# Four gates ahead in the merge, another order of the first head's jobs, and the final norm one tile behind, in an encoder block on eight cores

## The chip, the cores and the metric

The kernel runs on the eight cores of one Trainium2 chip. Each core has one element of the batch (2048 tokens of 1024 channels) and the same weights; the cores exchange nothing. The time is that of the slowest core, in device microseconds, the median of the runs shown. TensorE is PE, ScalarE ACT, VectorE DVE, GpSimd POOL, SyncE SP.

## The reference

One layer of an encoder: a half-step SwiGLU, an RMSNorm, three mixers side by side (neighbourhood attention, differential attention with a position bias, cross-attention into 256 memory tokens), each with its own projection, merged by sigmoid gates, an output projection, a second half-step SwiGLU and a final RMSNorm. Cut to what the change touches:

```python
h = rmsnorm(x, mix_norm)
proj = h @ w_in                       # queries, keys, values of the mixers
o_diff = differential_attention(dq[0], dq[1], dk[0], dk[1], dv, lam, slopes)   # 4 heads
y_diff = o_diff @ w_br_diff
g = sigmoid(h @ w_gate + b_gate).reshape(b, s, 3, d_model)
merged = g[:, :, 0] * y_na + g[:, :, 1] * y_diff + g[:, :, 2] * y_mem
x = x + merged @ w_out
x = x + 0.5 * swiglu(rmsnorm(x, ffn2_norm), ffn2_w_gate, ffn2_w_up, ffn2_w_down)
return rmsnorm(x, final_norm)
```

## The kernel before

The residual x (16 tiles of 128 tokens) and the transposed normed activations hT stay in the on-chip memory for the whole kernel. Each engine runs one program written out by hand, and the engines meet at semaphores alone: a wait names a count, and everything behind a wait on the same engine is held by it. The stages follow each other on PE: first SwiGLU (`pe_ffn`), keys and values of the memory, memory attention and its merge, neighbourhood attention and its merge, differential attention and its merge, output projection, second SwiGLU. PSUM has eight banks of 128x512 f32; bk(0) to bk(2) are single banks (B in the profile), bk(3) to bk(6) the two pairs (P), bk(7) the last (B again).

**Merge** (`pe_merge`, L762; `act_merge`, L794; `dve_merge`), once for each branch b. 32 units, each 128 output channels by 512 tokens. On PE a unit is a gate (8 matmuls, L770) and a branch projection (4 matmuls, L781). ACT takes the sigmoid of the gate (L799), DVE multiplies the branch by it (L807) and, for b above 0, adds it to the merged sum (L810). Gates lie in three banks in turn, 3 to 5, branches in banks 0 to 2. PE does three gates, then `last_turn` (the transposes of the attention's last block, whose copy the branches wait for), then branch i and gate i + 3 in turn; the last three branches have no gate between them. POOL loads the weights (`pool_merge`, L757 and L760), two chunks ahead, by counts of gates and branches done. In the third merge the last turn is `job_t(16)` (L1235), which waits for the last block of the differential attention: DVE's chain `block_end` (L1312 to L1323), two small functions of ACT, and L1327; DVE's copy of the turned block is L1333.

**First head** (`first_head`, L1144, in `pe_df`; `dve_df`). Before the loop over 256 units (score tiles of 128 keys by 512 queries by two maps) PE computes the first head's keys (4 jobs, L1136), values (4 jobs of 32 matmuls of 128 columns, L1141) and first query block (L1132), in banks `FIRST`, and DVE copies them out (keys L1284 and L1285, values L1288, queries L1294 and L1301). Each copy counts d_free. A unit of the loop is two scores (L1181, L1185 to L1187), ACT's exponential over a pair of banks (L1274), eight value matmuls into banks 0 to 2 (L1197), and pieces of the next blocks' jobs in bank 7. Scores 0 and 1 go ahead of the loop, into the pairs of banks 3 to 6.

**Output and final norm** (`pe_out` L1388, `dve_out`, `act_final` L1370, `dve_final` L1379). The last group of the second SwiGLU's down projection makes a tile of x by two times six matmuls (L494) in banks 4 and 5; DVE adds each to x (L547). ACT squares and sums the finished tile (L1375) and takes the inverse root by Ln and Exp (L286, L288). DVE multiplies the tile by the root and the gain (L1384), for tile t - 3 behind the additions of tile t, and for tiles 13 to 15 at the end; SP stores each tile (L1514) through four buffers.

Of the kernel before, what the change touches and what calls it, by code (L numbers as in the profile page):

```python
# [13 lines left out]
NT = 16  # L14
# [23 lines left out]
    + ["lam", "lamx", "wo_p", "wo_x"]  # L38
# [104 lines left out]
def build_nc():  # L143
# [63 lines left out]
    rsm = stat[:, 40:42]  # L207
    tmps = [stat[:, 48 + 4 * i:52 + 4 * i] for i in range(4)]
# [64 lines left out]
    with contextlib.ExitStack() as es:  # L273
# [248 lines left out]
        def dve_ffn(e, s):  # L522
            for gi in range(4):
# [17 lines left out]
                for t in range(NT):  # L541
# [9 lines left out]
                    if s == 2 and gi == 3 and t >= 3:  # L551
                        dve_final(e, t - 3)
# [209 lines left out]
        def pe_merge(e, b, last_turn, ready, count):  # L762
            def gate(i):
# [3 lines left out]
                if i >= 3:  # L767
                    e.wait_ge(sm["g_sig"], 32 * b + i - 2)
                for k in range(KD):
                    ins = e.matmul(bk(3 + i % 3), lhsT=wgts[b][sl][:, k, :], rhs=hT[:, k, n * 512:(n + 1) * 512],  # L770
                                   start=(k == 0), stop=(k == KD - 1))
# [13 lines left out]
            for i in range(3):  # L785
                gate(i)
            last_turn()
            e.wait_ge(sm[ready], count)
            for i in range(32):
                branch(i)  # L790
                if i + 3 < 32:
                    gate(i + 3)

        def act_merge(e, b):  # L794
            for i in range(32):
# [3 lines left out]
                e.activation(out=sigs[b][i % 2], in_=bk(3 + i % 3), func=AF.Sigmoid, bias=par[:, bcol:bcol + 1]  # L799
# [273 lines left out]
        FIRST = [6, 7, 5, 3, 4, 6, 7, 5, 3]  # L1073
# [56 lines left out]
        def pe_df(e):  # L1130
# [13 lines left out]
            def first_head():  # L1144
                e.wait_ge(sm["wsl0"], wsl_due[8])
                for n in range(4):
                    if n == 2:
                        e.wait_ge(sm["g_sig"], 64)
                    for k in range(KD):
                        ins = k_mm(bk(FIRST[n]), 0, n, k)  # L1150
                    ins.then_inc(sm["d_job"], 1)
                for g in range(4):
                    for tt in range(4):
                        for k in range(KD):
                            ins = v_mm(bk(FIRST[4 + g]), 0, g, tt, k)
                            if g and tt == 0 and k == 0:
                                ins._wait_ge(sm["d_free"], g)
                    ins.then_inc(sm["d_job"], 1)
                for k in range(KD):
                    ins = q_mm(bk(FIRST[8]), 0, k)  # L1160
                    if k == 0:
                        ins._wait_ge(sm["d_free"], 4)
# [89 lines left out]
            first_head()  # L1252
            scores(0)
            scores(1)
            for U in range(256):
# [25 lines left out]
        def dve_df(e):  # L1281
# [60 lines left out]
            e.wait_ge(sm["d_zero"], 5)  # L1342
            for n in range(4):
# [220 lines left out]
```

## Time and profile before

| | us |
|---|---|
| median of 3 runs (lowest, highest) | 1839.29 (1838.84, 1840.04) |
| the profiled execution, its own time | 1838.65 |
| its span, slowest core (core 0) | 1837.1 |
| spans of the other cores | 1832.3 to 1835.9 |
| PE busy, share of the span | 1786.2, 97% |
| DVE busy | 794.4, 43% |
| ACT busy | 716.4, 39% |
| POOL busy | 137.4, 7% |

A busy PE is not PE at its full rate: the ends of matmuls are modelled, so the rate is read from the distance between starts. The mean granted clock of the eight cores is 0.995 to 0.997. The rest is read in order of time: "[2.20 <-DVE R L1327]" behind a row says that the engine stood idle for 2.20 us before it, until that line's instruction on DVE had ended.

### The profile page before, as it was taken

How to read it: one execution, taken by the hardware profiler on the slowest of the kernel's cores; microseconds unless marked ns; L12 is line 12 of the kernel's file. 1: busy time of each engine (PE TensorE's matmuls, PEld its weight loads, DVE VectorE, ACT ScalarE, POOL GpSimd, SP SyncE). 2: the span in 40 equal slices, each digit the busy share in tenths (PEclk: the TensorE clock that was granted, in tenths of full speed). 3: DMA queues.
4: the chain of work that ended last, by engine and by line, in shares of the span. 5: the costliest groups of instructions: out<-in, count | busy, mean ns of one | idle time of the engine just before them, and what ended most of it. 6: DMA issues, size and time to landing. Idle time of an engine off the chain costs nothing.

```text
span 1837.1 us, 29117 instructions; the slowest of 8 cores (1832.3 to 1837.1 us)
## 1 busy us (share of the span) xinstructions
PE 1786.2 (97%) x11814; PEld 927.3 (50%) x11814; DVE 794.4 (43%) x1321; ACT 716.4 (39%) x998; POOL 137.4 (7%) x164
## 2 busy tenths in 40 slices
PE   7999999999999999999999999999999999999997
PEld 4444444444554455544577777654454444444443
DVE  3243332422743256655444544545552333314228
ACT  5610111021843266642387887852461101110125
POOL 1010000000011110025000000002100100000000
PEclk9999999999999999999999999999999999999999
DMA  9570413413042333055010101016620704134004
GB/s 176 141 92 1 56 25 46 58 23 35 12 53 24 46 36 53 2 52 49 9 19 2 19 2 19 2 11 85 72 41 7 92 0 52 29 47 58 1 1 184
DMA packets 128720, 79.53 MB, mean 43 GB/s; under 512 B 68880, under 2 KB 116400, under 8 KB 128592
## 3 DMA queue, kind: packets, MB, share of 16 engines
q0 software_dynamic: 123184, 59.03, 26.6%
q1 hardware_dynamic: 5408, 18.64, 3.1%
q8 instruction: 99, 1.62, 0.4%
q14 instruction: 29, 0.24, 0.0%
HBM read 128.28 MB, written 8.39 MB: 74 GB/s over the span
## 4 chain that ended last, share of the span: by engine, by line
PE 91%; ACT 4%; DVE 2%; DMA 1%; issue 1%; POOL 0%; DVEq 0%; SPq 0%; ACTq 0%; POOLq 0%
PE P L494 17%; PE B L440 16%; PE P L770 9%; PE P L456 8%; PE B L456 8%; PE B L1197 5%; PE B L781 4%; PE P L1181 4%; PE B L919 3%; PE P L1401 2%; ACT R L1274 2%; PE B L915 2%; PE B L1132 2%; PE B L655 2%; PE B L952 1%; PE B L1141 1%
## 5 line engine op out<-in xcount | busy, mean ns | idle before, releaser
L507 ACT ACTIVATE R<-B 128x512 f32<-128x512 f32 x176 | 105.0, 597 | 699.0 <-PE B L440 698.9
L440 PE MATMUL B<-hT,R 128*128 128x512 bf16 x1408 | 332.3, 379 | 2.5 <-DMA R<-ffn_w_gate 1.6
L494 PE MATMUL P<-R 128*128 128x512 bf16 x1408 | 313.0, 379 | 1.1 <-DVE xs L547 0.3
L1274 ACT ACTIVATE R<-P 128x1024 bf16<-128x1024 f32 x256 | 253.5, 1023 | 74.6 <-PE P L1181 38.1
L547 DVE SCALAR_TENSOR_TENSOR xs<-P,xs 128x512 f32<-128x512 f32 x256 | 176.8, 691 | 112.9 <-PE P L494 112.2
L440 PEld LDWEIGHTS B<-hT,R 128*128 128x128 bf16 x1408 | 137.1, 98 | 167.7 <-issue 4.4
L494 PEld LDWEIGHTS P<-R 128*128 128x128 bf16 x1408 | 132.1, 97 | 175.5 <-issue 28.9
L770 PE MATMUL P<-hT,R 128*128 128x512 bf16 x768 | 182.5, 382 | 0.0
L531 DVE TENSOR_TENSOR R<-B,R 128x512 bf16<-128x512 f32 x88 | 60.8, 691 | 245.4 <-PE B L456 238.0
L456 PE MATMUL B<-hT,R 128*128 128x512 bf16 x704 | 166.3, 379 | 0.1
L456 PE MATMUL P<-hT,R 128*128 128x512 bf16 x704 | 166.3, 379 | 0.0
L531 DVE TENSOR_TENSOR R<-P,R 128x512 bf16<-128x512 f32 x88 | 60.8, 691 | 236.4 <-PE P L456 224.3
L1197 PEld LDWEIGHTS B<-R 128*128 128x128 bf16 x2048 | 134.4, 98 | 52.1 <-DVE R L1308 1.6
L1197 PE MATMUL B<-R 128*128 128x129 bf16 x2048 | 158.9, 220 | 1.0 <-DVE R L1308 0.6
L799 ACT ACTIVATE R<-P,par 128x512 f32<-128x512 f32 x96 | 65.8, 687 | 184.1 <-DVE R L807 176.4
L807 DVE TENSOR_TENSOR R<-B,R 128x512 f32<-128x512 f32 (+1 forms) x96 | 66.3, 691 | 129.2 <-PE B L781 129.2
L770 PEld LDWEIGHTS P<-hT,R 128*128 128x128 bf16 x768 | 75.6, 99 | 91.7 <-issue 3.2
L1181 PE MATMUL P<-R 128*128 128x512 bf16 x384 | 114.1, 379 | 0.9 <-ACT R L1274 0.9
L456 PEld LDWEIGHTS B<-hT,R 128*128 128x128 bf16 x704 | 68.8, 98 | 83.4 <-issue 0.6
L456 PEld LDWEIGHTS P<-hT,R 128*128 128x128 bf16 x704 | 68.8, 98 | 82.6
L781 PE MATMUL B<-R 128*128 128x512 bf16 x384 | 98.4, 381 | 2.2 <-DVE R L1333 0.8
L993 ACT ACTIVATE R<-P 128x1024 bf16<-128x1024 f32 (+1 forms) x80 | 77.8, 980 | 46.1 <-PE P L934 46.1
(165 smaller groups left out, 1696.7 us busy)
## 6 DMA issues: line engine op xcount, KB each, us to landing
R<-ffn_w_gate POOLq DMA_DIRECT2D x22, 512.0 KB, 8.9
R<-ffn_w_up POOLq DMA_DIRECT2D x22, 512.0 KB, 11.5
R<-ffn_w_down POOLq DMA_DIRECT2D x6, 1536.0 KB, 19.1
y<-R SPq DMA_DIRECT2D x16, 512.0 KB, 2.6
R<-w_in POOLq DMA_DIRECT2D x28, 256.0 KB, 6.7
xs<-x SPq DMA_DIRECT2D x12, 512.0 KB, 7.6
R<-w_gate POOLq DMA_DIRECT2D x24, 256.0 KB, 4.5
R<-nab POOLq DMA_DIRECT2D x4, 768.0 KB, 7.3
```

Of the source, the lines that this page charges most:

```text
L440: ins = e.matmul(bk(u % 2), lhsT=wgs[s][sl][:, k, cc * 128:(cc + 1) * 128], rhs=hT[:, k, n * 512:(n + 1) * 512], start=(k == 0), stop=(k = ...
L456: ins = e.matmul(bk(2 + u % 2), lhsT=wus[s][sl][:, k, cc * 128:(cc + 1) * 128], rhs=hT[:, k, n * 512:(n + 1) * 512], start=(k == 0), stop= ...
L494: ins = e.matmul(bk(4 + d % 2), lhsT=actT[:, c, t * 128:(t + 1) * 128], rhs=wds[gi % 2][:, c, j * 512:(j + 1) * 512], start=(c == 0), stop ...
L507: e.activation(out=sgs[u % 2], in_=bk(u % 2), func=AF.Silu)._wait_ge(sm[f"f{s}_gate"], u + 1).then_inc(sm[f"f{s}_silu"], 1)
L531: e.tensor_tensor(out=actT[:, cl, n * 512:(n + 1) * 512], in0=bk(2 + u % 2), in1=sgs[u % 2], op=ALU.mult)._wait_ge(sm[f"f{s}_up"], u + 1). ...
L547: e.scalar_tensor_tensor(out=xt, in0=bk(4 + d % 2), scalar=0.5, in1=xt, op0=ALU.mult, op1=ALU.add)._wait_ge(sm[f"f{s}_down"], d + 1).then_ ...
L770: ins = e.matmul(bk(3 + i % 3), lhsT=wgts[b][sl][:, k, :], rhs=hT[:, k, n * 512:(n + 1) * 512], start=(k == 0), stop=(k == KD - 1))
L781: ins = e.matmul(bk(i % 3), lhsT=wbrs[b][sl][:, k, :], rhs=oT[:, k, n * 512:(n + 1) * 512], start=(k == 0), stop=(k == 3))
L993: e.activation(out=naE[U % 4][:, :, 0:w], in_=pairs[U % 2][:, :].rearrange("p (h n) -> p h n", h=2)[:, :, 0:w], func=AF.Exp)._wait_ge(sm[" ...
L1181: ins = e.matmul(ps, lhsT=kk, rhs=ql if kt // 4 < n else qr, start=True, stop=True)
L1197: ins = e.matmul(banks[a // 3][:, (a % 3) * 129:(a % 3) * 129 + 129], lhsT=dE[U % 3][:, m * 512 + j * 128:m * 512 + j * 128 + 128], rhs=dv ...
L1274: e.activation(out=dE[U % 3], in_=pairs[U % 2][:, :], func=AF.Exp, bias=-SLOPES[blk // 4] * 512.0 * abs(kt // 4 - blk % 4))._wait_ge(sm["d ...
```

## The change

Three edits. (1) In every merge PE does four gates ahead of the last turn, in banks 3 to 6, and then branch i and gate i + 4; the output projection takes its banks in another order, with counts to match. (2) The first head's jobs run as query block, four keys, values 0 and 1, scores 0 and 1, values 2 and 3, in other banks, and DVE's copies in the same order of jobs; the loop starts when the ninth copy has been counted. (3) The final product of a tile stands one tile behind the additions in place of three. ACT sums the last tile's squares in two halves, each scaled by 1/1024 within the square, and joins them in the Ln by its bias (first half plus epsilon, one small DVE addition); DVE multiplies it and SP stores it in halves.

```diff
--- before.py
+++ after.py
@@ -35,7 +35,7 @@
     + [f"d_{k}" for k in ("zero", "one", "con", "aug0", "aug1", "job", "free", "qr", "s", "exp", "acc", "raw", "rc", "w",
                           "ms", "ln", "rs", "wn", "oT")]
     + [f"g_{k}" for k in ("yp", "gp", "sig", "y", "m")]
-    + ["lam", "lamx", "wo_p", "wo_x"]
+    + ["n4_half", "lam", "lamx", "wo_p", "wo_x"]
 )
 
 
@@ -205,6 +205,7 @@
     sublnc = stat[:, 37:38]
     ssm = stat[:, 38:40]
     rsm = stat[:, 40:42]
+    half = stat[:, 44:48]
     tmps = [stat[:, 48 + 4 * i:52 + 4 * i] for i in range(4)]
 
 
@@ -548,8 +549,11 @@
                                                )._wait_ge(sm[f"f{s}_down"], d + 1).then_inc(sm[f"f{s}_x"], 1)
                     if s == 1 and gi == 3 and t >= 4:
                         dve_norm_tile(e, 2, t - 4, 8)
-                    if s == 2 and gi == 3 and t >= 3:
-                        dve_final(e, t - 3)
+                    if s == 2 and gi == 3 and t >= 1:
+                        if t == NT - 1:
+                            e.tensor_scalar(out=half[:, 2:3], in0=half[:, 0:1], scalar1=EPS, scalar2=None, op0=ALU.add
+                                            )._wait_ge(sm["n4_ss"], NT).then_inc(sm["n4_half"], 1)
+                        dve_final(e, t - 1)
 
 
         def act_mem_norm(e, i):
@@ -764,10 +768,10 @@
                 c, n, sl = i // 4, i % 4, i // 4 % 2
                 if n == 0:
                     e.wait_ge(sm[f"wg{sl}"], 16 * (4 * b + c // 2 + 1))
-                if i >= 3:
-                    e.wait_ge(sm["g_sig"], 32 * b + i - 2)
+                if i >= 4:
+                    e.wait_ge(sm["g_sig"], 32 * b + i - 3)
                 for k in range(KD):
-                    ins = e.matmul(bk(3 + i % 3), lhsT=wgts[b][sl][:, k, :], rhs=hT[:, k, n * 512:(n + 1) * 512],
+                    ins = e.matmul(bk(3 + i % 4), lhsT=wgts[b][sl][:, k, :], rhs=hT[:, k, n * 512:(n + 1) * 512],
                                    start=(k == 0), stop=(k == KD - 1))
                 ins.then_inc(sm["g_gp"], 1)
 
@@ -782,21 +786,21 @@
                                    start=(k == 0), stop=(k == 3))
                 ins.then_inc(sm["g_yp"], 1)
 
-            for i in range(3):
+            for i in range(4):
                 gate(i)
             last_turn()
             e.wait_ge(sm[ready], count)
             for i in range(32):
                 branch(i)
-                if i + 3 < 32:
-                    gate(i + 3)
+                if i + 4 < 32:
+                    gate(i + 4)
 
         def act_merge(e, b):
             for i in range(32):
                 bcol = 32 + GIDX[b] * 8 + i // 4
                 if i >= 2:
                     e.wait_ge(sm["g_y"], 32 * b + i - 1)
-                e.activation(out=sigs[b][i % 2], in_=bk(3 + i % 3), func=AF.Sigmoid, bias=par[:, bcol:bcol + 1]
+                e.activation(out=sigs[b][i % 2], in_=bk(3 + i % 4), func=AF.Sigmoid, bias=par[:, bcol:bcol + 1]
                              )._wait_ge(sm["g_gp"], 32 * b + i + 1).then_inc(sm["g_sig"], 1)
 
         def dve_merge(e, b):
@@ -1070,7 +1074,7 @@
                     nj += 1
         JOB["T", 16] = nj
 
-        FIRST = [6, 7, 5, 3, 4, 6, 7, 5, 3]
+        FIRST = {"q": 7, "k": [3, 4, 5, 6], "v": [7, 0, 1, 2]}
 
         def load_df_w(e, h):
             li = 8 + h
@@ -1143,23 +1147,23 @@
 
             def first_head():
                 e.wait_ge(sm["wsl0"], wsl_due[8])
+                for k in range(KD):
+                    ins = q_mm(bk(FIRST["q"]), 0, k)
+                ins.then_inc(sm["d_job"], 1)
                 for n in range(4):
-                    if n == 2:
-                        e.wait_ge(sm["g_sig"], 64)
+                    e.wait_ge(sm["g_sig"], 61 + n)
                     for k in range(KD):
-                        ins = k_mm(bk(FIRST[n]), 0, n, k)
+                        ins = k_mm(bk(FIRST["k"][n]), 0, n, k)
                     ins.then_inc(sm["d_job"], 1)
-                for g in range(4):
-                    for tt in range(4):
-                        for k in range(KD):
-                            ins = v_mm(bk(FIRST[4 + g]), 0, g, tt, k)
-                            if g and tt == 0 and k == 0:
-                                ins._wait_ge(sm["d_free"], g)
-                    ins.then_inc(sm["d_job"], 1)
-                for k in range(KD):
-                    ins = q_mm(bk(FIRST[8]), 0, k)
-                    if k == 0:
-                        ins._wait_ge(sm["d_free"], 4)
+                e.wait_ge(sm["d_free"], 1)
+                first_values(0)
+                e.wait_ge(sm["g_y"], 64)
+                first_values(1)
+
+            def first_values(g):
+                for tt in range(4):
+                    for k in range(KD):
+                        ins = v_mm(bk(FIRST["v"][g]), 0, g, tt, k)
                 ins.then_inc(sm["d_job"], 1)
 
             def scores(U):
@@ -1250,8 +1254,12 @@
                     job_t(blk)
 
             first_head()
+            e.wait_ge(sm["d_free"], 5)
             scores(0)
             scores(1)
+            first_values(2)
+            first_values(3)
+            e.wait_ge(sm["d_free"], 9)
             for U in range(256):
                 e.wait_ge(sm["d_exp"], U + 1)
                 if U + 2 < 256:
@@ -1340,12 +1348,12 @@
                 e.memset(dv[b][:, :, 128:129], 1.0).then_inc(sm["d_one"], 1)
             e.wait_ge(sm["lam"], 5)
             e.wait_ge(sm["d_zero"], 5)
+            free_q(bk(FIRST["q"]), 0, 0)
             for n in range(4):
-                free_k(bk(FIRST[n]), 0, n, n)
+                free_k(bk(FIRST["k"][n]), 0, n, n + 1)
+            e.wait_ge(sm["d_one"], 3)
             for g in range(4):
-                free_v(bk(FIRST[4 + g]), 0, g, 4 + g)
-            e.wait_ge(sm["d_one"], 3)
-            free_q(bk(FIRST[8]), 0, 8)
+                free_v(bk(FIRST["v"][g]), 0, g, 5 + g)
             for blk in range(16):
                 if blk:
                     raw(blk)
@@ -1368,13 +1376,23 @@
 
 
         def act_final(e):
-            for t in range(NT):
+            for t in range(NT - 1):
                 e.wait_ge(sm["f2_x"], 96 + 2 * t + 2)
                 if t:
                     e.wait_ge(sm["n4_ss"], t)
                 e.activation(out=junk_o, in_=xs[:, t, :], func=AF.Square,
                              accum_out=ss[:, t:t + 1]).then_inc(sm["n4_ss"], 1)
                 inverse_root(e, 4, t, 1, t + 1)
+            for j in range(2):
+                e.wait_ge(sm["f2_x"], 96 + 2 * NT - 1 + j)
+                e.wait_ge(sm["n4_ss"], NT - 1 + j)
+                e.activation(out=junk_o[:, 0:512], in_=xs[:, NT - 1, j * 512:(j + 1) * 512], func=AF.Square,
+                             scale=1.0 / 32.0, accum_out=half[:, j:j + 1]).then_inc(sm["n4_ss"], 1)
+            e.wait_ge(sm["n4_half"], 1)
+            e.activation(out=half[:, 3:4], in_=half[:, 1:2], func=AF.Ln, bias=half[:, 2:3]
+                         )._wait_ge(sm["n4_ss"], NT + 1).then_inc(sm["n4_ln"], 1)
+            e.activation(out=rstd[:, NT - 1:NT], in_=half[:, 3:4], func=AF.Exp, scale=-0.5
+                         )._wait_ge(sm["n4_ln"], NT).then_inc(sm["n4_rstd"], 1)
 
         def dve_final(e, t):
             if t == 0:
@@ -1384,6 +1402,15 @@
             e.scalar_tensor_tensor(out=outb[t % 4], in0=xs[:, t, :], scalar=rstd[:, t:t + 1], in1=gfin,
                                    op0=ALU.mult, op1=ALU.mult)._wait_ge(sm["n4_rstd"], t + 1).then_inc(sm["n4_ob"], 1)
 
+        def dve_final_last(e):
+
+            t = NT - 1
+            e.wait_ge(sm["out3"], 48)
+            for j in range(2):
+                c = slice(j * 512, (j + 1) * 512)
+                e.scalar_tensor_tensor(out=outb[t % 4][:, c], in0=xs[:, t, c], scalar=rstd[:, t:t + 1], in1=gfin[:, c],
+                                       op0=ALU.mult, op1=ALU.mult)._wait_ge(sm["n4_rstd"], t + 1).then_inc(sm["n4_ob"], 1)
+
 
         def pe_out(e):
             e.wait_ge(sm["wout"], 64)
@@ -1392,13 +1419,13 @@
                 if i % 8 == 0:
                     e.wait_ge(sm["g_m"], 61 + i // 8)
                 if i < 3:
-                    e.wait_ge(sm["g_sig"], 94 + i)
+                    e.wait_ge(sm["g_sig"], 93 + i)
                 elif i == 3:
                     e.wait_ge(sm["g_y"], 95)
                 else:
                     e.wait_ge(sm["wo_x"], i - 3)
                 for k in range(KD):
-                    ins = e.matmul(bk((5, 3, 4, 0)[i % 4]),
+                    ins = e.matmul(bk((3, 4, 5, 0)[i % 4]),
                                    lhsT=mergedT[:, k, t * 128:(t + 1) * 128], rhs=wout[:, k, j * 512:(j + 1) * 512],
                                    start=(k == 0), stop=(k == KD - 1))
                 ins.then_inc(sm["wo_p"], 1)
@@ -1409,7 +1436,7 @@
             for i in range(32):
                 t, j = i // 2, i % 2
                 xt = xs[:, t, j * 512:(j + 1) * 512]
-                e.tensor_tensor(out=xt, in0=bk((5, 3, 4, 0)[i % 4]), in1=xt, op=ALU.add
+                e.tensor_tensor(out=xt, in0=bk((3, 4, 5, 0)[i % 4]), in1=xt, op=ALU.add
                                 )._wait_ge(sm["wo_p"], i + 1).then_inc(sm["wo_x"], 1)
                 if j and t >= 4:
                     dve_norm_tile(e, 3, t - 4, 16)
@@ -1465,8 +1492,7 @@
             dve_merge(e, 2)
             dve_out(e)
             dve_ffn(e, 2)
-            for t in range(13, 16):
-                dve_final(e, t)
+            dve_final_last(e)
 
         def pool(e):
             e.wait_ge(sm["xa1"], 16)
@@ -1509,11 +1535,15 @@
             e.dma_start(out=memraw, in_=mem_d.rearrange("(t p) d -> p t d", p=128)).then_inc(sm["mem"], 16)
             e.wait_ge(sm["wo_p"], 32)
             e.dma_start(out=gfin, in_=gfin_d[:, :]).then_inc(sm["gfin"], 16)
-            for t in range(NT):
+            for t in range(NT - 1):
                 e.wait_ge(sm["n4_ob"], t + 1)
                 e.dma_start(out=y_d[t * 128:(t + 1) * 128, :], in_=outb[t % 4]).then_inc(sm[f"out{t % 4}"], 16)
+            for j in range(2):
+                c = slice(j * 512, (j + 1) * 512)
+                e.wait_ge(sm["n4_ob"], NT + j)
+                e.dma_start(out=y_d[(NT - 1) * 128:NT * 128, c], in_=outb[3][:, c]).then_inc(sm["out3"], 16)
             for i in range(4):
-                e.wait_ge(sm[f"out{i}"], 64)
+                e.wait_ge(sm[f"out{i}"], 80 if i == 3 else 64)
 
         block.tensor(pe)
         block.scalar(act)
```

## Rows read from the trace of the kernel before

**Rows 1.** The page, the chain that ended last, by engine
```profile
PE 91%; ACT 4%; DVE 2%; DMA 1%; issue 1%; POOL 0%; DVEq 0%; SPq 0%; ACTq 0%; POOLq 0%
```

**Rows 2.** PE in order of time, third merge: start, us, what [idle before, releaser]
```profile
1216.96 5.34 PE L770 MATMUL P<-hT,R 128*128 128x512 bf16 x24
1224.50 0.38 PE L1235 MATMUL B<-identb,R 128*128 128x128 bf16 x4 [2.20 <-DVE R L1327]
1225.66 1.87 PE L781 MATMUL B<-R 128*128 128x512 bf16 x4 [0.77 <-DVE R L1333]
```

**Rows 3.** DVE in order of time, the same place
```profile
1223.51 0.69 DVE L1327 TENSOR_TENSOR R<-R,stat 128x512 bf16<-128x512 f32 x1 [0.60 <-ACT stat L1269]
```

**Rows 4.** Windows of half a us (busy by engine, then granted clock, DMA, GB/s)
```profile
901.00:901.50 0.50, 0.14 (x2) 0.00 (x0) 0.00 (x0) 0.50 (x1) 0.00 (x0) 0.71 0.00 0
...
904.50:905.00 0.50, 0.50 (x9) 0.48 (x8) 0.00 (x0) 0.00 (x0) 0.00 (x0) 0.87 0.00 0
...
1225.50:1226.00 0.50, 0.34 (x1) 0.14 (x2) 0.00 (x0) 0.50 (x1) 0.00 (x0) 0.50 0.00 0
...
1228.50:1229.00 0.50, 0.50 (x3) 0.19 (x2) 0.50 (x1) 0.50 (x1) 0.00 (x0) 0.61 0.00 0
```

**Rows 5.** PE in order of time, first head of the differential attention
```profile
881.53 1.89 PE L1136 MATMUL P<-hT,R 128*128 128x512 bf16 x8
...
888.44 3.74 PE L1141 MATMUL P<-R,hT 128*128 128x128 bf16 x64
...
895.58 1.89 PE L1132 MATMUL P<-hT,R 128*128 128x512 bf16 x8
899.89 0.38 PE L1186 MATMUL P<-R 128*128 128x512 bf16 x1 [2.42 <-DVE R L1301]
...
901.80 0.37 PE L1185 MATMUL P<-R 128*128 128x256 bf16 x1 [0.66 <-ACT R L1274]
```

**Rows 6.** DVE in order of time, the same stretch
```profile
883.45 0.69 DVE L810 TENSOR_TENSOR R<-R 128x512 bf16<-128x512 f32 x1
...
884.80 0.68 DVE L1284 CAST R<-P 64x512 bf16<-64x512 f32 x1
...
890.49 0.69 DVE L1288 CAST R<-P 128x512 bf16<-128x512 f32 x1
...
897.51 1.39 DVE L1294 TENSOR_SCALAR R<-P 64x512 bf16<-64x512 f32 x2 [1.03 <-PE P L1132]
898.94 0.59 DVE L1301 COPY R<-R 64x512 bf16<-64x512 bf16 x2
```

**Rows 7.** Tail: ACT, DVE in order of time, a window, stores (page)
```profile
1789.78 1.28 ACT L286 ACT_TABLE_LOAD   x1
...
1791.40 0.20 ACT L288 ACTIVATE stat<-stat 128x1 f32<-128x1 f32 x1
...
1828.95 1.06 ACT L1375 ACTIVATE R<-xs 128x1024 bf16<-128x1024 f32 x1 [1.11 <-DVE xs L547]
...
1830.45 0.20 ACT L288 ACTIVATE stat<-stat 128x1 f32<-128x1 f32 x1
...
1790.41 0.69 DVE L547 SCALAR_TENSOR_TENSOR xs<-P,xs 128x512 f32<-128x512 f32 x1 [0.60 <-PE P L494]
...
1828.71 4.86 DVE L1384 SCALAR_TENSOR_TENSOR R<-xs,stat,R 128x1024 f32<-128x1024 f32 x4
...
1834.00:1836.00 2.00, 0.00 (x0) 0.00 (x0) 0.00 (x0) 0.00 (x0) 0.00 (x0) 0.50 1.00 401
...
y<-R SPq DMA_DIRECT2D x16, 512.0 KB, 2.6
```

**Rows 8.** PE in order of time, start of the second branch's attention; second merge
```profile
648.28 1.89 PE L919 MATMUL B<-hT,R 128*128 128x512 bf16 x8 [1.56 <-ACT R L983]
...
795.70 0.82 PE L952 MATMUL B<-R 128*128 128x65 bf16 x12 [0.78 <-DVE R L1027]
796.33 6.57 PE L770 MATMUL P<-hT,R 128*128 128x512 bf16 x24
```

## Prediction

> **What bounds the kernel now.** I read the page's chain of waits first [rows 1]: TensorE (PE) is 91% of it, so only time in which PE stands idle or runs slowly, and what follows its last matmul, can be won. The views in order of time then show where. In the third merge [rows 2] PE does its three gates, stands for 2.20 us until DVE's L1327 has ended [rows 3], turns four tiles, and stands 0.77 us for their copy. In the first head [rows 5] it stands 2.42 us between the query job and the scores, and again, 0.66 us, until ScalarE (ACT) has done the first exponential. The windows [rows 4] show a second loss at both places: the granted clock goes from 1.00 (2.4 GHz) to 0.50 (1.2 GHz) and stays there for about 3.4 us, each time after PE stood for 2 to 3 us. The last part is the tail [rows 7]: when the last down matmuls are added, VectorE (DVE) still has four final multiplications, and the last store follows.
>
> **Prices.** A job of 8 matmuls of 512 columns: (888.44 - 881.53)/4 = 1.73 us [rows 5], so 0.216 each; a branch (4) 0.86; a down tile (12) 2.59. A values job of 32 narrow matmuls: (895.58 - 888.44)/4 = 1.79. From the end of PE's job to the start of DVE's copy: the query job ends at 895.58 + 1.73 = 897.31, DVE starts at 897.51 [rows 6], so 0.20. From the end of a copy to PE: 898.94 + 0.59 = 899.53 to 899.89 [rows 5, 6], so 0.36.
>
> **Merge, four gates ahead.** In all three merges the fourth gate goes ahead of the last turn. In the first two PE does no less and waits no less: what it waits for there is transposes, copy, branch, a chain that starts behind the gates. I take 0 for both; if a gate did hide a wait there it could be no more than one wait of this kind (0.77, third merge), and nothing in these merges could cost more than that. In the third the last turn waits for L1327, which does not depend on the gates. The gates end at 1216.96 + 4 x 1.73 = 1223.87 in place of 1222.15, L1327 ends at 1224.20, so the turn and branch 0 start when they did, 1225.66, and the gate that stood behind branch 0 is already done: **-1.73**. Bounds: 0 if the turn were held up by just that gate, -1.73 if not; the row puts L1327 0.33 later than the gates, so I take the whole.
>
> The third merge's clock: it fell by 1225.5, and the slice 1228.50 (0.61) puts the rise at 1228.89 [rows 4]. PE worked from 1225.66 to 1228.89 at half rate and lost half of 3.23: 1.6. With the gate in the hole PE stands 0.63 + 0.77 = 1.40 us, with 0.4 of transposes between, in place of 2.97. The nearest rows: in front of 648.28 it stood 1.56 us and the job behind it took 1.89 [rows 8], a job's time at 2.4 GHz as in [rows 5]; but the three gates at 796.33 took 6.57 [rows 8] where those at 1216.96 took 5.34 [rows 2], and the last wait in front of them was 0.78. The gain lies between 0 and 1.6; I take **-1.6**, as one hole of 1.40 is nearest to that of 1.56.
>
> Later in each merge the order is the same, a gate's bank now comes free from the fourth gate before it, and four branches trail the last gate where three did. DVE's pair of operations for one of them takes at most 2 x 0.69 = 1.38 [rows 6], PE's branch 0.86: DVE ends up to 0.52 later in the second and third merges. Hidden both times: the output projection waits for its first merged part, which is ready 2.59 - 0.20 - 1.38 = 1.0 us before PE gets there, and the readers of its banks are done; the weight loads on POOL's queue are issued by the same counts, with chunks 0 and 1 already there, and SP's queue has nothing in this stretch.
>
> **First head.** PE's order is now query, four keys, two values, two scores, two values, loop, from 881.53 on. Query and keys 5 x 1.73 = 8.64 to 890.17; two values 3.57 to 893.74; scores 0 and 1 take 1.09 (five 512-column matmuls' worth, 2560 columns, with small ones between) to 894.83; two values 3.57 to 898.40. Here the new wait stands: the loop wants the ninth free, the copy of values 3: 0.20 + 0.69 [rows 6] + 0.36 = 1.25, so the loop starts at 899.65. Before it started at 901.80 [rows 5]. **-2.15**. Behind that wait are scores 2 and the next query job, and ACT and DVE wait for nothing else, as exponentials 0 and 1 have long been done: the 0.66 us wait for ACT is gone with them. The other new waits: scores 0 wants five copies. DVE starts them at 884.80 + 0.52 = 885.3, query 2.02 (897.51 to 899.53), keys 5.69 (884.80 to 890.49): 893.0, plus 0.36 is 893.4, against PE's 893.74. Covered by 0.35 us; each us beyond costs PE one. Values 0 wants the query's copy (by 887), values 1 the last product of the merge (by 884): covered by 3 us and more. Bounds 0 and -3.1 (both old waits whole); the sum is worked out step by step, so I take it.
>
> The first head's clock: half from 901.2 (slice at 0.71) to 904.63 (slice at 0.87) [rows 4]; PE worked in it from 901.80, so lost 2.83/2 = **1.4**. The hole is now one of 1.25, shorter than the 1.56 that kept its clock. Bounds 0 and -1.4; I take it whole.
>
> **The final norm.** Behind every tile from the second on DVE now does the final product of the tile before. Its root is ready from 1828.95 to 1830.65, plus 0.14, some 1.85 us behind the tile's last addition [rows 7], and a tile is 2.59 us apart: covered by 0.7. Only the first is not: the table load puts the first root's end at 1791.60 [rows 7], where DVE is free at 1790.41 + 0.69 = 1791.1. The product runs to 1791.60 + 1.21 = 1792.8, the next addition to 1793.5, and the matmuls of tile 3, which want its bank, start at 1793.65 and not at about 1792.78: **+0.87**. Bounds: 0, and +1.2, one product whole. The loads and stores move with it: SP issues each store two tiles sooner, and no store waits for another.
>
> At the end DVE has, behind its last addition (next start 1828.71), one small addition of 128x1 (0.2 at most, by ACT's 128x1 at 1830.45), the product of tile 14 (4.86/4 = 1.2) and two halves (0.6 each). The last root needs 1.70 for a whole tile; with half a tile left it is 1.2 to 1.7, I take 1.3: 1830.3, which comes 0.2 behind tile 14's product. DVE ends near 1831.5 in place of 1833.57. The stores ran back to back there, 401 GB/s from 1834 to 1836, so 512 KB in 1.3 us, and landed 2.6 us from issue [rows 7]: the last at 1833.57 + 2.6 = 1836.2. Landing less 1.3 for the bytes and about 0.4 behind them leaves 0.9 from issue to the first byte. Now tile 14 is issued at 1830.1, moves from 1831.0, and it and both halves take 2.6: 1833.6, plus 0.1 as before. **-2.5**. Bounds: -2.0 if half a tile lands no faster than a whole one (DVE's 2.0 alone), -2.9 if the last root comes 0.4 sooner.
>
> The page "DMA: Bandwidth & Descriptors" of the Trainium skill, section "Anatomy of one DMA — SWDGE (gpsimd) path", fits a transfer as a fixed 2.0 us and its bytes by 436 GB/s. By that fit the last half tile (262,144 bytes) would take 2.6 us from 1831.5 and land at 1834.1, and the tail would bring 2.1 and not 2.5, an estimate from that page; a whole tile would take 3.2, where this trace has 2.6.
>
> **Sum.** -1.73 - 1.6 - 2.15 - 1.4 + 0.87 - 2.5 = -8.5. The profiled execution took 1838.65 (span 1837.1); the median is 0.64 above it, so 1830.15 becomes 1830.8. About 0.2% (3.7 us) is what can be told from no change.
>
> **Rivals.**
> A. The clock falls all the same at one or both places: for it the slow gates at 796.33, with a last wait of 0.78 us in front; against it the job at 648.28, behind 1.56 us [rows 8]. It gives 1832.3 (one) to 1833.8 (both). Chance 0.15.
> The Trainium skill's page "TensorE: Matmul & The Clock Gate", section "A second HAM failure mode: psum-queue depth-cycling", says that short idle times between groups of matmuls can bring the clock down and up again; by that this rival would hold, and this trace agrees with it at 796.33 and not at 648.28.
> B. The tail gives nothing, as the delay of +0.87 is as large as what the cut stores bring (rows of half the size, or a root that comes late): 1832.4. For it: stores already run back to back; against it: two whole products, 2.4 us, go from behind the last addition [rows 7]. Chance 0.07.
> C. Slower: the root comes late at every tile, not at the first alone. Place: DVE's product at tiles 1 to 14. It decides once ACT's chain of 1.85 us exceeds the 2.59 between tiles; then each tile pays up to a product whole, 1.21: 14 x 1.21 - 0.87 = 16.1 more, 1846.9. Against it: 0.7 us to spare in every tile. Chance 0.02.
> D. It does not do what it says: gate 3 and the new order are held by a bank or a count that I read as free (five copies late, chunk 1's weights late), so that the holes only move. The tail alone remains, 1837.7: same. Chance 0.05.
>
> **Numbers.** Forecast 0.71, 1829.4 to 1832; A 0.15; B 0.07; C 0.02; D 0.05. Range 1829.2 to 1834.0: forecast, A and B, with the bounds. Faster by over 0.2% (below 1835.6): 0.93; within: 0.05; slower: 0.02.
>
> **What would show it.** Right: third merge's branch 0 about 8.7 us behind the start of four gates, with a clock of 1.00 behind it; PE going from values 1 to scores without a hole; one wait of some 1.2 us for L1288's copy (values 3) before the loop, on a full clock; one stall near 0.9 at down tile 3; DVE's work ending near 3 us behind the last addition. Wrong: a granted clock of 0.50 behind either hole; a wait in front of scores 0; a stall at each down tile; a last store as far behind the last matmul as before (8 us).

## The result, and the profile after

The changed kernel took 1834.87 us (median of seven runs), the kernel before 1839.47 beside it; the ratio is 0.9974, 95% interval 0.9962 to 0.9986. That is 4.6 us faster where 8.5 were forecast, and outside the range given. (In one of the seven runs, as in some runs of most kernels here, the cores of one die took tens or hundreds of us longer; the ratios, and the medians in the experiments, are of the other runs, whose median here is 1834.2.)

The gain is not missing everywhere. The spans of the cores, which were 1832.3 to 1837.1 us before, are now spread over 12.7 us:

```profile
core 0: 1828.3 us, clock 0.999
core 1: 1823.3 us, clock 0.999
core 2: 1832.8 us, clock 0.996
core 3: 1836.0 us, clock 0.995
```

Core 3 is the slowest. Its waits of PE between 780 and 880 us (us in total, times, longest) have one that the kernel before has on none of its eight cores, in the second merge:

```profile
PE P L774 <- DMA R<-w_gate: 5.4, 1, 5.4
```

A stage below runs, on every core, from the start of one of these to the next: the first gate of a merge, its first branch, the first head's first job, the first value product of the loop, the output projection, the last down projection, and its end. In us:

```
stage                                   before, 8 cores   changed, 8 cores   forecast
first merge, first gate to its end      83.8 to 84.0      83.8 to 84.0       0
second merge, first gate to branch 0    6.1 to 7.5        7.8 to 9.2         +1.73
second merge, branch 0 to first head    77.7              76.0 to 83.3       -1.73
first head, to the first value product  22.7 to 23.0      19.4               -3.55
third merge, first gate to branch 0     8.5 to 8.7        8.4 to 8.7         0
third merge, branch 0 to output         79.0 to 79.4      75.97              -3.33
last down projection                    43.0              43.9               +0.87
its end to the end of the span          8.8 to 9.0        6.3 to 6.4         -2.5
```

All lines but one came near the working: the second merge up to branch 0 but for a fall of the clock on some cores that was there before too, the others within 0.2 us of it on the mean core. The second merge from branch 0 to the first head is where it goes wrong, on cores 2, 3, 4 and 7 (80.3, 83.3, 80.1, 77.1).

**The first head** (PE in order of time, core 1) answers to [rows 5]:

```profile
885.16 3.74 PE L1145 MATMUL B<-R,hT 128*128 128x128 bf16 x64
888.74 0.38 PE L1190 MATMUL P<-R 128*128 128x512 bf16 x1
...
889.83 3.74 PE L1145 MATMUL B<-R,hT 128*128 128x128 bf16 x64
894.55 0.27 PE L1189 MATMUL P<-R 128*128 128x256 bf16 x1 [0.98 <-DVE R L1296]
...
895.09 1.03 PE L1136 MATMUL B<-hT,R 128*128 128x512 bf16 x4
```

Scores follow values 0 and 1 without a hole, the new wait is for values 3's copy (L1296, which was L1288), and the four matmuls of the next query job take 1.03: full rate.

**The third merge** (the same view) answers to [rows 2]:

```profile
1208.35 7.07 PE L774 MATMUL P<-hT,R 128*128 128x512 bf16 x32
1215.86 0.38 PE L1239 MATMUL B<-identb,R 128*128 128x128 bf16 x4 [0.44 <-DVE R L1335]
1217.02 1.02 PE L785 MATMUL B<-R 128*128 128x512 bf16 x4 [0.78 <-DVE R L1341]
1217.88 1.89 PE L774 MATMUL P<-hT,R 128*128 128x512 bf16 x8
```

The fourth gate fills most of the hole, branch 0 stands 8.67 us behind the first gate as before, and it takes 1.02 where it took 1.87. In windows of half a us (as [rows 4]) the granted clock is now 1.00 behind both holes on this core:

```profile
894.50:895.00 0.50, 0.45 (x5) 0.45 (x6) 0.00 (x0) 0.00 (x0) 0.00 (x0) 1.00 0.00 0
...
1217.50:1218.00 0.50, 0.50 (x4) 0.24 (x3) 0.00 (x0) 0.00 (x0) 0.00 (x0) 1.00 0.33 22
```

**The final norm** (DVE, core 1; L1402 is a whole product, L1411 a half) answers to [rows 7]:

```profile
1778.46 0.69 DVE L548 SCALAR_TENSOR_TENSOR xs<-P,xs 128x512 f32<-128x512 f32 x1 [0.60 <-PE P L495]
1779.68 1.28 DVE L1402 SCALAR_TENSOR_TENSOR R<-xs,stat,R 128x1024 f32<-128x1024 f32 x1 [0.53 <-ACT stat L289]
...
1817.61 0.14 DVE L554 TENSOR_SCALAR stat<-stat 128x1 f32<-128x1 f32 x1
1817.67 1.27 DVE L1402 SCALAR_TENSOR_TENSOR R<-xs,stat,R 128x1024 f32<-128x1024 f32 x1
1819.16 1.41 DVE L1411 SCALAR_TENSOR_TENSOR R<-xs,stat,R 128x512 f32<-128x512 f32 x2 [0.21 <-ACT stat L1394]
```

The first product waits 0.53 us for the root behind the table load; the last root comes 0.2 behind tile 14's product; behind its last addition (from 1817.61 here, 1828.71 before) DVE works 2.96 us and not 4.86.

**The second merge, core 3.** A chunk is the weights of four units; chunk 3's gate weights are wanted at gate 12. POOL in order of time; L761 loads gate weights, L764 branch weights, L1084 the first head's three weight slices:

```profile
805.56 0.89 POOL L761 DMA_DIRECT2D R<-w_gate  x1 [14.85 <-PE P L774]
814.97 0.75 POOL L764 DMA_DIRECT2D R<-w_br_na  x1 [8.51 <-PE B L785]
815.71 2.65 POOL L1084 DMA_DIRECT2D R<-w_in  x3
818.33 0.91 POOL L761 DMA_DIRECT2D R<-w_gate  x1
```

Core 0 of the kernel before, the same place:

```profile
807.47 0.89 POOL L757 DMA_DIRECT2D R<-w_gate  x1 [16.23 <-PE P L770]
813.18 0.75 POOL L760 DMA_DIRECT2D R<-w_br_na  x1 [4.83 <-PE B L781]
813.93 2.65 POOL L1080 DMA_DIRECT2D R<-w_in  x3
817.49 0.88 POOL L757 DMA_DIRECT2D R<-w_gate  x1 [0.91 <-PE P L770]
```

What matters is the last row of each. Before, POOL had issued the three slices and stood for 0.91 us until gate 7 was done; then it issued chunk 3's gate weights. Now gate 7 is done one branch sooner, POOL is still at the slices, and the weights go out right behind them. Gate 12, which wants them, comes a whole unit (2.59 us) sooner after branch 3, but their issue only 0.95 us (818.33 - 814.97 = 3.36 us behind the branch weights' issue in place of 817.49 - 813.18 = 4.31). So the load has 1.6 us less. The transfer on core 3 of the changed kernel, us from its issue at the end of the line:

```profile
R<-w_gate POOLq DMA_DIRECT2D x1, 256.0 KB, 14.2
```

The same on core 0 of the kernel before:

```profile
R<-w_gate POOLq DMA_DIRECT2D x1, 256.0 KB, 8.5
```

PE in order of time on core 3 of the changed kernel:

```profile
826.33 1.03 PE L785 MATMUL B<-R 128*128 128x512 bf16 x4
832.74 3.57 PE L774 MATMUL P<-hT,R 128*128 128x512 bf16 x8 [5.38 <-DMA R<-w_gate]
```

The windows of 1 us there (granted clock third from the end):

```profile
829.00:830.00 1.00, 0.00 (x0) 0.00 (x0) 0.00 (x0) 0.00 (x0) 0.88 (x2) 0.78 0.79 89
830.00:831.00 1.00, 0.00 (x0) 0.00 (x0) 0.00 (x0) 0.00 (x0) 1.00 (x1) 0.50 0.32 26
```

PE stands 5.38 us and works at half rate behind it: the stage is 83.3 - 76.0 = 7.3 us longer than where nothing waits, 5.4 of wait and 1.9 of clock.

Landing less wait is the time from issue at which PE wants the weights. On the four cores that wait it is 14.2 - 5.4, 11.6 - 2.8, 11.2 - 2.4 and 9.8 - 1.0: 8.8 us each time. With three gates ahead it is 10.4, as the runs below show where a wait fell there (11.9 - 1.5). So the change took 1.6 us of slack from this one load, as the issue rows say. It also landed later: 6.1 to 8.8 us from issue on the eight cores before (mean 7.4), 7.5 to 14.2 after (mean 9.9). That it is issued closer behind the slices would fit, but is not shown: two kernels below with three gates ahead and the slices in front had landings up to 10.5 and 11.9 on one core. Without these late landings the smaller slack would just have been enough.

### The profile page after: what moved, and what is told of

It is laid out like the page before. It is cut to its first block, busy times and chain, and to the rows that moved or that the text cites. A ratio compares the mean times of both kernels' runs of the same rounds, so it can differ in the third digit from the quotient of the medians.

```text
span 1836.0 us, 29130 instructions; the slowest of 8 cores (1823.3 to 1836.0 us)
## 1 busy us (share of the span) xinstructions
PE 1786.4 (97%) x11814; PEld 927.7 (51%) x11814; DVE 794.1 (43%) x1323; ACT 717.2 (39%) x1000; POOL 137.2 (7%) x164
## 4 chain that ended last, share of the span: by engine, by line
PE 90%; ACT 4%; DMA 2%; DVE 2%; issue 1%; POOL 0%; SPq 0%; DVEq 0%; ACTq 0%; POOLq 0%
PE P L495 16%; PE B L441 16%; PE P L774 8%; PE P L457 8%; PE B L457 8%; PE B L1201 5%; PE B L785 4%; PE P L1185 4%; PE B L923 3%; PE P L1428 2%; ACT R L1282 2%; PE B L919 2%; PE B L1136 2%; PE B L1145 2%; PE B L659 2%; PE B L956 1%
## 5 line engine op out<-in xcount | busy, mean ns | idle before, releaser
L1282 ACT ACTIVATE R<-P 128x1024 bf16<-128x1024 f32 x256 | 253.7, 1024 | 70.6 <-PE P L1185 38.0
```

The lines of the kernel that those rows point to most:

```text
L1282: e.activation(out=dE[U % 3], in_=pairs[U % 2][:, :], func=AF.Exp, bias=-SLOPES[blk // 4] * 512.0 * abs(kt // 4 - blk % 4))._wait_ge(sm["d ...
```

## The experiments

Ratios are against the kernel before on the same chip, and "mean core" is the mean of the eight spans over the executions that the ratio takes. T in an expectation is the theory that it follows; for the second merge it is that the three slices, in front of chunk 3's gate weights on POOL's queue, make them late.

**Loads ahead.** The three slices go out where POOL stood for 8.5 us.

```diff
 pool_merge(e, b, c):
     e.dma_start(out=wgts[b][sl], ...)
+    if b == 1 and c == 2:
+        load_df_w(e, 0)
...
 pool_df_beside(e, c):
-    if c == 2:
-        load_df_w(e, 0)
```

> The changed kernel with one move on POOL's queue: the three loads of the first head's projection weights are issued in the second merge between the gate weights and the branch weights of chunk 2 (where POOL stood for 8.5 us), no longer behind the branch weights. Theory T (the loads stand in front of chunk 3's gate weights, which the fourth gate made due one unit sooner): the wait of 1.0 to 5.4 us for gate weights at gate 12 is gone on every core, the second merge's body (branch 0 to first head) is 75.97 us on all cores, and the slowest core's time is 1829 to 1832. Rival R1 (chunk 3's load is late by itself, from what all cores move then): the wait stays at 1 to 5 us on three or four cores and the time at 1833 to 1836. Rival R2 (POOL's memsets hold the load): the same as R1, as they stay where they are.

Measured: ratio 0.9950 (0.9933 to 0.9968), 1830.7; no core waits for gate weights; the second merge's body is 75.97 to 76.25 on all cores; spans 1826.7 to 1827.7. As T says, and at the time that was forecast for the change. R1 and R2 both had the wait stay; landings here are 5.8 to 7.6. The ratio rests on three executions.

**Three gates ahead in the second merge.** `ahead = 3 if b == 1 else 4`, banks and counts to match; POOL's program as in the change.

> The changed kernel with three gates ahead in the second merge alone, four in the first and third, POOL's program untouched. T: gate 12 is due one unit (2.6 us) later and POOL issues its weights 1 us behind the first head's; landing 6 to 9 us as in the kernel before, no wait for gate weights, second merge's body 77.7, from four gates to branch 0 6.1 us, time 1829.5 to 1832. R1: waits of 1 to 3 us remain on some cores. If four gates in the second merge were worth something by themselves, this kernel would be slower than the one with the loads ahead by up to 1.7 us; T says the two are the same within 1 us.

Measured: 1831.4, ratio 0.9955 (0.9943 to 0.9967), landings 6.7 to 11.6. Two cores still wait, by 0.4 and 1.3 us, where landing took 10.8 and 11.6: not "no wait", as T had it. The due time is 10.4 here and not 8.8; the fourth gate moves the due time, and is not what makes the landing long. This kernel and the one above differ by 0.7 us, within their intervals, so no gain from four gates in the second merge is seen.

**Memsets later.** The memsets of chunks 3 to 5 in chunks 5 and 6.

> The changed kernel with POOL's memsets of the query and key buffers moved from chunks 3 to 5 of the second merge to chunks 5 and 6; the first head's weights stay in front of chunk 3's gate weights. T: the wait at gate 12 stays as in the changed kernel, 1 to 5 us on some of the cores, time 1832 to 1837. R2 (the memsets slow the loads): the wait is gone, landing under 9 us on all cores, time 1829 to 1832.

Measured: 1843.9, ratio 1.0017 (1.0007 to 1.0026), slower than either theory had it. Every core waits, one to three times. On five cores the first wait is the known one, at gate 12 (0.9 to 3.3 us; landing on all cores 7.7 to 12.1), with the memsets moved away, so they do not make it. The others are new: POOL spends 7.2 us on memsets in one chunk and then 3.7 and eleven small loads in the next, and the gate weights queue behind them, as POOL in order of time shows on core 4, and PE at gate 24 behind it:

```profile
853.14 3.53 POOL L1094 MEMSET R<- 128x4096 bf16 x1
856.79 3.72 POOL L1099 MEMSET R<- 64x2048 bf16 x2
860.47 0.89 POOL L761 DMA_DIRECT2D R<-w_gate  x1
```

PE in order of time, the same core:

```profile
867.08 3.44 PE L774 MATMUL P<-hT,R 128*128 128x512 bf16 x8 [2.27 <-DMA R<-w_gate]
```

POOL's queue has little room anywhere in this merge; R2 falls, and what delays a gate load can be POOL's own time as well as the bytes.

**Loads ahead, and the table early.** The first experiment with one small Ln on ACT ahead of the final norm's loop.

```diff
+e.activation(out=stat[:, 61:62], in_=epsb[:, 0:1], func=AF.Ln)
 for t in range(NT - 1):
```

> As the kernel with the weights ahead, and one small Ln on ACT behind the last Silu, so that the table is loaded while ACT stands idle before the last down projection. T: the stall at down tile 3 (0.87 us in the last down projection, 43.88 in place of 43.03) is gone, the product of tile 0 starts right behind the addition; 0.8 to 0.9 us below the kernel with the weights ahead alone, 1828 to 1831, the fastest of the four. If another cause (DVE's own order) makes the stall, the last down projection stays at 43.88 and the time does not move.

Measured: 1831.0, ratio 0.9948 (0.9936 to 0.9961), mean core 1827.3. The first product starts right behind the addition (DVE, core 1):

```profile
1783.04 0.69 DVE L548 SCALAR_TENSOR_TENSOR xs<-P,xs 128x512 f32<-128x512 f32 x1 [0.60 <-PE P L495]
1783.64 1.28 DVE L1403 SCALAR_TENSOR_TENSOR R<-xs,stat,R 128x1024 f32<-128x1024 f32 x1
```

and the down projection is 43.27: 0.62 of the 0.87 is gone, and 0.24 stays. It is there without any wait for a root: in both orders every second tile takes 2.83 us in place of 2.59 once products stand between the additions, and that begins two tiles sooner now. The 0.8 to 0.9 us that were expected in the time did not show: it can't be told from the kernel with the loads ahead alone (mean core 1827.25), whose last down projection is 43.9. In the two profiles another stage took back as much. The second merge up to branch 0, where the clock falls on some cores, has a mean of 9.1 us here and 8.4 there.

**Twice the loads.** The second head's three slices too in front of chunk 3's gate weights.

> The changed kernel with the second head's three loads issued right behind the first head's, in front of chunk 3's gate weights (six loads of 256 KB in place of three): the suspected cost doubled. T: chunk 3's gate weights are issued 2.65 us later (near 820.7 on a clock where branch 3 ends at 814.4) and land behind 768 KB more, about 4.5 us at the 170 GB/s of the windows; every core waits at gate 12, by 4 to 10 us, the clock falls behind it, and the time is 1837 to 1845. R1 (the gate weights are late by themselves, not for what stands in front of them): waits as in the changed kernel, 1 to 5 us on some cores, 1833 to 1837.

Measured: 1842.6, ratio 1.0020 (1.0010 to 1.0029). All eight cores wait, by 7.9 to 11.2 us; landing 14.1 to 17.4; due 6.2 us from the issue. The expected time holds (1837 to 1845), with waits somewhat longer than the 4 to 10 that were expected. Core 2, PE's waits in the second merge:

```profile
PE P L774 <- DMA R<-w_gate: 11.2, 1, 11.2
```

**The parts alone**, each on the kernel before. Merge alone: four gates in all merges, the old order of the first head in banks 7, 3, 4, 5, 6, 7, 3, 4, 5. Head alone: three gates, the new order. Tail alone: the edits of the final norm.

> The kernel before with the merge edit alone (four gates ahead, banks and counts to match; the old order of the first head in other banks). T: third merge from four gates to branch 0 unchanged at 8.7, its body 76.0 in place of 79.2 (-3.2, the gate in the hole and the clock); second merge: waits for gate weights of 1 to 5 us at gate 12 on some cores; in all 1836 to 1840, that is between 3.2 below and 1 above the kernel before. Rival (four gates cost nothing in the second merge, the loss of the changed kernel comes with the new first head): no such wait, 1836 to 1836.5.

Measured: 1838.4, ratio 0.9997 (0.9988 to 1.0006). Third merge's body 75.97 (before 79.0 to 79.4), four cores held up at gate 12 by 0.4 to 1.7 us (the second merge's body 0.5 to 1.9 us longer there; 1 to 5 were expected), mean core 2.3 us below the kernel before. Of the 3.2 us won in the third merge little is left in the time of the slowest core: 0.8 us, and by the interval at most 2.2. The waits stand without the new head, so the rival, which has the loss come from it, falls.

> The kernel before with the first head's new order alone (three gates ahead, banks to match). T: from the first job to the first value product 19.4 in place of 22.9, nothing else moves: -3.5, time 1835.5 to 1836.5. If the clock's share (1.4) were not won without the rest, it would be -2.1.

Measured: 1836.3, ratio 0.9985 (0.9975 to 0.9995), the stage 19.43 on all cores, -3.5 us there. The clock's share is won. The time moved by 2.9 us, with an interval of 0.9 to 4.6. One core waited 0.25 us for gate weights at gate 12 (landing 10.5).

> The kernel before with the final norm's edit alone. T: last down projection 43.9 in place of 43.0 (+0.87), from its end to the end of the span 6.3 in place of 8.9 (-2.6): -1.7, time 1837.2 to 1838.2. If the whole-tile store were what ends it, the gain behind the down projection would be 2.0 and the total -1.1.

Measured: 1837.7, ratio 0.9993 (0.9985 to 1.0002), down projection 43.9, behind it 6.3 to 6.5. The stages moved as expected; the time alone could not tell -1.7 from -1.1 or from none. One core waited 1.5 us for gate weights although three gates were ahead, behind a landing of 11.9: the kernel before was close to this wait too.

**Loads behind, beside the change once more.** The slices go out behind chunk 3's gate weights (`c == 3` in place of `c == 2` in the first diff), and the changed kernel is run again on the same chip.

> The changed kernel with the first head's three loads issued behind chunk 3's gate weights, in front of its branch weights (as many bytes in the same stretch, none in front of the gate weights). T (what counts is what stands in front of them in the queue): chunk 3's gate weights are issued near 816 (on a clock where branch 3 ends at 814.4) and land in 4 to 6 us, no core waits at gate 12, the second merge's body is 76.0 on all cores, time 1829.5 to 1831.5, as with the loads ahead. R1 (so many bytes from all cores at once make the gate weights late wherever they stand): landing 8 us and more, waits on some cores, 1832 and more.

> The changed kernel once more, unchanged, beside the one with the loads behind, on the same chip. T: chunk 3's gate weights land 8 to 14 us after issue, 8.8 us behind it PE wants them: waits on two to four cores of 0.3 to 5 us, time 1832.5 to 1837, mean of the eight spans near 1828.5. If the first result was an accident of its chip, the time is 1830 to 1831 and no core waits.

Measured: 1831.0 and 1836.55; ratios 0.9952 (0.9938 to 0.9965) and 0.9976 (0.9967 to 0.9985). With the loads behind, the gate weights land 4.5 to 7.1 us from issue and no core waits. POOL of core 2, and the landing there (6.8):

```profile
817.16 0.88 POOL L761 DMA_DIRECT2D R<-w_gate  x1 [0.96 <-PE P L776]
818.03 2.65 POOL L1086 DMA_DIRECT2D R<-w_in  x3
```

```profile
R<-w_gate POOLq DMA_DIRECT2D x1, 256.0 KB, 6.8
```

The change as it is waits on six of eight cores (two to four were expected), by 0.6 to 3.8 us, landing less wait again 8.8; core 5, the slowest, in the second merge:

```profile
PE P L774 <- DMA R<-w_gate: 3.8, 1, 3.8
```

The mean core of the two is 1827.8 and 1830.6, so 2.8 us of wait and clock on a mean core; the slowest is 1.8 above the mean with the loads behind and 3.9 above it with the change. Both together are most of the 5.5 us between them. As many bytes move in the same stretch in both, and only what stands in front of the gate weights differs: R1 falls. What stands in front acts twice. The landing is shorter without it, and POOL, not held by it, issues the weights as soon as gate 7 is done, so that with four gates ahead PE wants them 10.4 us from issue or later, and not after 8.8.

The page "DMA: Bandwidth & Descriptors" of the Trainium skill, section "Two DMAs through the same engine are not ordered", says that within one queue of one DMA engine descriptors start in order but are pipelined; the pair of kernels agrees, with landings of 4.5 to 7.1 ahead of the slices and 7.4 to 12.6 behind them. By the fit that the prediction quotes from the same page of the Trainium skill, section "Anatomy of one DMA — SWDGE (gpsimd) path", four loads of 256 KB one behind the other would be there after 2.0 + 2.4 = 4.4 us, an estimate; the rows have 6.1 to 14.2, so the measurement decides.

## Why the prediction was off

**The step that failed** is the sentence on POOL's queue in the part on the merge: "the weight loads on POOL's queue are issued by the same counts, with chunks 0 and 1 already there". It costed the four gates at nothing in the second merge. With it stands "nothing in these merges could cost more than that", 0.77 us, which the second merge broke. The counts are the same, but the gates that fulfil and use them come one branch sooner, and the branch weights' wait between them does not; the three slices then stand in the way. In its place the runs showed a load due 8.8 us from issue in place of 10.4, and landing after up to 14.2. The second merge's body was longer than where nothing waits by up to 0.25 us on four cores and 1.1 to 7.3 us on the four others of the profiled execution, and as the time is that of the slowest core, this cost some 4 us of the median. The working read POOL's rows for what is issued and not for how long each load took: 8.5 us for this one (core 0), due after 10.4, was to be seen, and a slack of 2 us on a load that eight cores make at once had to be a bound. A wait of up to 5.4 us could not be read from that profile, whose longest landing was 8.8. Rival D named late weights, but those of chunk 1, and took the gain with them; it was neither its place nor its price.

**The steps of the sum that held.** First head and its clock: -3.5 (forecast -3.55). Third merge: -3.2 (-3.33), of which the change of clock was seen on all cores. First merge: 0, as forecast. Table load at the first product: +0.87 in the down projection, a match that is partly luck: the wait is worth 0.62, and 0.24 comes from products beginning two tiles sooner, which the working left out. Tail: -2.6 (-2.5), and here two sizes were off and cancelled. The working took 2.6 us from issue to landing for the last store before, the median of all 16, where the last one took 3.0 to 3.2 (read on three cores); and it had the last half issued 0.24 us too early, landing after 2.1 us where it took 2.4. The Trainium skill's fit that the prediction sets beside it is for transfers issued from GpSimd, and these stores are SP's. The sum of -8.5 fits the kernels with the loads moved: 1830.7 to 1831.0, with mean cores 8.8 to 9.2 below that of the kernel before; the intervals of the gain lie between 5.9 and 12.3 us, so the times alone would not tell it closely, and the stages do.

**The rivals.** A (the clock falls all the same) did not happen behind holes of 1.0 and of 0.44 + 0.78 us, on any core of the change's two profiles, nor of any other kernel with these edits (19.4 and 75.97 us for the two stages throughout). But waits for the weights brought it: core 4's gate behind 2.44 us took 3.40. By the rule of the Trainium skill that the prediction quotes under A (page "TensorE: Matmul & The Clock Gate", section "A second HAM failure mode: psum-queue depth-cycling"), short idle times can bring the clock down. This trace agrees at the end of the neighbourhood attention, where it fell on four of eight cores, and not at these two holes. B and C did not happen; no tile but the first waits for its root.

## What to carry to other kernels

When one engine's order is moved by an operation, list every load that is issued by its counts and write down, for each, issue, landing and due time. A count that is fulfilled sooner helps only where the issuing queue is free to use it; where it is not, the load moves forward less than its use does. Put bulk loads that are not due behind the ones that are, or into a hole of the issuing queue; three loads moved were worth 5.5 us here on one chip, more than the 3.7 that the change had kept on it. And read all cores: a wait that hits some cores in each execution takes its longest, not its mean, from the result.

## What the runs showed of the hardware

The landing of one 256 KB load behind three others varied from 7.5 to 14.2 us between the cores of the changed kernel and from 6.1 to 8.8 between those of the kernel before. A load with nothing in front of it (chunk 2's gate weights, all kernels) took 4.0 to 7.5. While these loads were under way, core 1 of the changed kernel (landing 7.5) moved 162 to 181 GB/s in each us from 814 to 819, and core 3 (14.2) 30 to 155 from 818 to 829: as much in its queue, at a lower rate. Where two neighbouring cores issued it at the same time of their own clocks (818.14 and 818.33) landings were the longest, 11.6 and 14.2; that cores hinder each other when they are in step would fit, but the offset between their clocks isn't in the profile, and it stays open. In the second merge of all kernels PE waited 43 times for gate weights by over 0.3 us. Behind the 19 waits of 0.4 to 1.7 us the granted clock stayed at 1.00 (2.4 GHz). Of the 24 of 2.0 us and more it fell to 0.50 (1.2 GHz) at 23, and stayed at 1.00 behind one of 2.9 us (core 7 of the changed kernel's second profile: the stage is 3.1 us longer, little more than the wait).

The length of the hole alone does not decide it. The old holes of the kernel before, 2.2 + 0.8 us in the third merge, kept the full clock on one core of the kernel with the head alone. PE in order of time, core 0, and a window behind it:

```profile
1219.40 0.38 PE L1235 MATMUL B<-identb,R 128*128 128x128 bf16 x4 [2.17 <-DVE R L1331]
1220.56 1.02 PE L781 MATMUL B<-R 128*128 128x512 bf16 x4 [0.77 <-DVE R L1337]
```

```profile
1221.00:1221.50 0.50, 0.50 (x4) 0.26 (x3) 0.00 (x0) 0.00 (x1) 0.00 (x0) 1.00 0.00 0
```

On the seven others the clock fell there. With the tail alone, core 3 kept it behind the old holes of the first head (2.41 and 0.66 us), and its stage took 21.7 us and not 22.7 to 23.0. So each of the two old holes brought the clock down on 23 of the 24 profiled cores that had it, and not on all.
